# Plain f32 products for the prefix tiles of a conv + gated-linear-attention block, in place of three products of rounded halves

## The edit

The two large products of a prefix tile (projection and update) are single plain f32 matmuls that read xt and xn in the landing buffers. No halves of xt and xn are made, nor of the folded weights (`wk`) and the decayed keys (`e_kd`). A landing buffer that held an xt or xn tile is now loaded anew after PE's use of it (`through`), not after its split.

```diff
-BY_POOL = set(FIRST[1:] + EARLIER + GATES[2:] + WOUT[1::2] + ["ga0", "up0"] + [n for n in FFN if n[:2] == "dn"])
+DIRECT = set(EARLIER)
+SPLITS = [n for n in STREAM if n not in DIRECT]
+BY_POOL = set(FIRST[1:] + GATES[2:] + WOUT[1::2] + ["ga0", "up0"] + [n for n in FFN if n[:2] == "dn"])
...
-        wk_hi = r_wkh.put("wk_hi", [KD, KA], F32R)
+        wk = r_wkh.put("wk", [KD, KA])
...
-        wk_lo = r_wkl.put("wk_lo", [KD, KA], F32R)
-        yg_hi = r_wkl.restart().put("yg_hi", [HEADS, OWN], F32R)
+        yg_hi = r_wkl.put("yg_hi", [HEADS, OWN], F32R)
...
-        e_hi = r_wka.put("e_hi", [2, DK], F32R)
-        e_lo = r_wka.put("e_lo", [2, DK], F32R)
+        e_kd = r_wka.put("e_kd", [2, DK])
...
-                engine.wait_ge(split_lo_p, [n for n in STREAM if n in BY_POOL].index(name) + 1)
+                engine.wait_ge(split_lo_p, [n for n in SPLITS if n in BY_POOL].index(name) + 1)
...
-                engine.wait_ge(split_lo_v, [n for n in STREAM if n not in BY_POOL].index(name) + 1)
+                engine.wait_ge(split_lo_v, [n for n in SPLITS if n not in BY_POOL].index(name) + 1)
...
                 n = PLACE[name]
                 if n >= RAW:
-                    split(sp, STREAM[n - RAW])
+                    if STREAM[n - RAW] in DIRECT:
+                        through(sp, STREAM[n - RAW])
+                    else:
+                        split(sp, STREAM[n - RAW])
                 sp.dma_start(raw[:, n % RAW], source(name)).then_inc(loaded[n % RAW], 16)
...
-                if i + 1 < PT:
-                    second_part(f"xt{i + 1}")
...
                     pool.tensor_tensor(e_ksum[:], e_ksum[:], e_dec[:, j % 2], ALU.add).then_inc(es_p, 1)
-                if i < PT:
-                    second_part(f"xn{i}")
                 if i >= PT - 1:
...
                     act.wait_ge(wka_in, 16)
-                    wk_a.done(act.activation(wk_hi[:, k], wka[:, k], ACT.Copy, scale=mods["gain1"][:, k:k + 1]), f"hi{k}")
+                    wk_a.done(act.activation(wk[:, k], wka[:, k], ACT.Copy, scale=mods["gain1"][:, k:k + 1]), f"fold{k}")
...
                     earlier_gate(j)
-                for name in {PT - 1: [f"xn{i}"], PT: [], PT + 1: ["og3"]}.get(i, [f"xt{i + 1}"]):
-                    first_part(name)
+                if i == PT + 1:
+                    first_part("og3")
                 if 1 <= i <= PT:
...
                     if j >= 2:
-                        act.wait_ge(ev_lo, j - 1)
+                        act.wait_ge(e_s, j - 1)
                         act.wait_ge(es_p, j - 1)
                     act.activation(e_dec[:, j % 2], bank[2][:, 0:DK], ACT.Exp).then_inc(e_e, 1)
-                if i < PT - 1:
-                    first_part(f"xn{i}")
                 if 1 <= i <= PT:
...
                         through(act, f"xn{j - 2}")
-                    act.activation(e_hi[:, j % 2], e_dec[:, j % 2], ACT.Copy, scale=e_rstd[:, j:j + 1]).then_inc(e_h, 1)
+                    act.activation(e_kd[:, j % 2], e_dec[:, j % 2], ACT.Copy, scale=e_rstd[:, j:j + 1]).then_inc(e_s, 1)
...
-            def fold(k0, k1):
-                for k in range(k0, k1):
-                    wk_a.wait(dve, f"hi{k}")
-                    wk_v.done(dve.scalar_tensor_tensor(wk_lo[:, k], wka[:, k], mods["gain1"][:, k:k + 1],
-                                                       wk_hi[:, k].bitcast(F32), ALU.mult, ALU.subtract), f"lo{k}")
...
-                if 1 <= i <= PT:
-                    dve.wait_ge(e_h, j + 1)
-                    dve.wait_ge(ev_k, j + 1)
-                    if j >= 2:
-                        through(dve, f"xn{j - 2}")
-                    dve.scalar_tensor_tensor(e_lo[:, j % 2], e_dec[:, j % 2], e_rstd[:, j:j + 1], e_hi[:, j % 2].bitcast(F32),
-                                             ALU.mult, ALU.subtract).then_inc(ev_lo, 1)
...
+            def landed(name):
+                n = PLACE[name]
+                pe.wait_ge(loaded[n % RAW], 16 * (n // RAW + 1))
+                return n % RAW
             def free(ins, name):
...
             def earlier_project(i):
-                s = made(f"xt{i}")
+                s = landed(f"xt{i}")
                 b = bank[i % 2]
                 if i == 0:
-                    wk_v.wait(pe, f"lo{KD - 1}")
+                    wk_a.wait(pe, f"fold{KD - 1}")
                 if i >= 2:
                     ev_g.wait(pe, "min", i - 2)
...
                 c = [slice(k * P, (k + 1) * P) for k in range(KD)]
-                ins = three(b[:, 0:KA], [(hi[:, s, c[k]], lo[:, s, c[k]], wk_hi[:, k], wk_lo[:, k]) for k in range(KD)])
+                for k in range(KD):
+                    ins = pe.matmul(b[:, 0:KA], raw[:, s, c[k]], wk[:, k], start=k == 0, stop=k == KD - 1)
                 free(ins, f"xt{i}")
...
-                s = made(f"xn{i}")
-                pe.wait_ge(e_h, i + 1)
-                pe.wait_ge(ev_lo, i + 1)
+                s = landed(f"xn{i}")
+                pe.wait_ge(e_s, i + 1)
                 if i == 0:
...
-                    for n, (x_part, k_part) in enumerate(((hi, e_hi), (hi, e_lo), (lo, e_hi))):
-                        ins = pe.matmul(m_bank[k], x_part[:, s, c], k_part[:, i % 2], start=i == n == k % 2 == 0,
-                                        stop=i == PT - 1 and n == 2, skip_group_check=True)
+                    ins = pe.matmul(m_bank[k], raw[:, s, c], e_kd[:, i % 2], start=i == k % 2 == 0,
+                                    stop=i == PT - 1, skip_group_check=True)
                 return ins
...
             def row_sum(name, h, b):

```

More of the change, by code:

```diff
@@ L364, in build_program @@
         h_a = Line(sem("h_a"), [f"{s}{k}" for s in ("gain", "hi") for k in range(KD)])
-        wk_a = Line(sem("wk_a"), [f"hi{k}" for k in range(KD)])
-        wk_v = Line(sem("wk_v"), [f"lo{k}" for k in range(KD)])
+        wk_a = Line(sem("wk_a"), [f"fold{k}" for k in range(KD)])
         cb_p = Line(sem("cb_p"), ["cb"])
@@ L387, in build_program @@
         e_g = Line(sem("e_g"), ["abs", "exp", "ln"])
-        e_e, e_aT, e_h, e_gh = sem("e_exp"), sem("e_aT"), sem("e_kdhi"), sem("e_gatehi")
+        e_e, e_aT, e_s, e_gh = sem("e_exp"), sem("e_aT"), sem("e_scaled"), sem("e_gatehi")
         ev_g = Line(sem("ev_g"), ["min", "la"])
@@ L392, in build_program @@
         ev_k = sem("ev_k")
-        ev_lo, ep_gl = sem("ev_kdlo"), sem("ep_gatelo")
+        ep_gl = sem("ep_gatelo")
         CONV_STEPS = [1, 2, 5, 3]
@@ L522, in second_part @@
                 n = PLACE[name]
-                pool.wait_ge(split_hi, n + 1)
+                pool.wait_ge(split_hi, SPLITS.index(name) + 1)
                 pool.tensor_tensor(lo[:, n % SPLIT], raw[:, n % RAW], hi[:, n % SPLIT].bitcast(F32),
@@ L537, in _ @@
             for n, name in enumerate(FIRST):
-                if STREAM[n + AHEAD] in FIRST + ["xt0"]:
+                if STREAM[n + AHEAD] in FIRST:
                     second_part(STREAM[n + AHEAD])
@@ L901, in second_part @@
                 n = PLACE[name]
-                dve.wait_ge(split_hi, n + 1)
+                dve.wait_ge(split_hi, SPLITS.index(name) + 1)
                 dve.tensor_tensor(lo[:, n % SPLIT], raw[:, n % RAW], hi[:, n % SPLIT].bitcast(F32),
@@ L1077, in mask @@
                 set_v.done(dve.tensor_copy(to, of.rearrange("p (a w) -> p a w", a=1).to_broadcast([P, NM // w, w])), f"mask{l}")
-            beside = {0: shift_columns, 2: lambda: fold(0, 4), 3: lambda: (own_gate(), fold(4, KD), shift_products()),
+            beside = {0: shift_columns, 3: lambda: (own_gate(), shift_products()),
                       4: lambda: own_subtract(0, 2), 5: lambda: own_subtract(2, 4), 7: lambda: own_subtract(4, 6),
```

## What the kernel has to compute

```python
mod = (silu(c) @ w_ada + b_ada)                       # sh1, sc1, gt1, sh2, sc2, gt2
h = rms_norm(x, g_mix) * (1.0 + sc1) + sh1
cv, cg, q, k, v, og, a_low = split(h @ w_in)
y_conv = silu(layer_norm(causal_depthwise_conv(cv * sigmoid(cg), conv_w)))   # 31 taps
log_a = log_sigmoid(a_low @ w_a2 + b_a2) / 16.0
# per head: S_t = diag(exp(log_a_t)) S_(t-1) + k_t^T v_t,  o_t = q_t S_t
y_gla = rms_norm(o, gla_norm_g) * silu(og)
x = x + gt1 * (concat(y_conv, y_gla) @ w_out)
h = rms_norm(x, g_ffn) * (1.0 + sc2) + sh2
x = x + gt2 * ((silu(gate) * up) @ w_ffn_out)         # gate, up = split(h @ w_ffn_in), 2816 wide
y = rms_norm(x, g_final) * (1.0 + scf) + shf
```

## Where the time went without the edit

| what | value |
| --- | --- |
| time, median of 3 runs | 563.66 us (563.23 to 564.31) |
| the profiled execution: span of its slowest core, core 4 | 566.4 us (cores: 557.8 to 566.4) |
| PE, DVE, ACT, POOL busy | 476.8, 455.9, 273.9, 234.8 us |
| updates of the prefix tiles run | from 156.1 to 306.3 us |
| granted PE clock, slices 12 to 21 of 40 (156 to 297 us) | 6 to 8 tenths |
| fastest slice of the DMA, of all 40 | 358 GB/s |

### Profiler output for the unedited kernel

The page is one execution under the profiler, slowest core; times in us unless marked ns, Lnnn a source line. Parts: engine busy times, 40 slices in busy tenths (PEclk is TensorE's granted clock), DMA queues, the critical chain, the costliest instruction groups (busy, mean ns, idle before and its releaser), DMA issues.

```text
span 566.4 us, 9731 instructions; the slowest of 8 cores (557.8 to 566.4 us)
## 1 busy us (share of the span) xinstructions
PE 476.8 (84%) x2962; PEld 430.1 (76%) x2962; DVE 455.9 (80%) x538; ACT 273.9 (48%) x471; POOL 234.8 (41%) x125
## 2 busy tenths in 40 slices
PE   1727989957688988887798899889999999999991
PEld 0426989856577977776697777779999999999991
DVE  1787999976999799999969537677877886897567
ACT  1244684542455456545544663554444444435423
POOL 0156757603566465664543134243223223223223
PEclk9999998986786687878767879989999999999996
DMA  8999757174345546344232285168967995986501
GB/s 224 312 312 349 258 186 224 45 231 164 129 146 163 165 149 193 115 147 150 74 113 76 75 273 215 70 195 277 316 224 251 297 303 192 293 294 200 173 0 74
DMA packets 30147, 108.31 MB, mean 191 GB/s; under 512 B 3457, under 2 KB 4114, under 8 KB 29842
## 3 DMA queue, kind: packets, MB, share of 16 engines
q1 hardware_dynamic: 29106, 104.04, 56.7%
q10 hardware_dynamic: 992, 3.67, 2.0%
HBM read 106.64 MB, written 1.05 MB: 190 GB/s over the span
## 4 chain that ended last, share of the span: by engine, by line
PE 54%; DVE 17%; issue 12%; DMA 7%; ACT 5%; SPq 1%; DVEq 1%; POOLq 0%; ACTq 0%
PE bank L1715 21%; PE bank L1364 7%; PE bank L1366 7%; PE bank L1365 7%; DVE conv L1144 6%; DMA ada<-ada 4%; PE bank L1540 4%; DMA ada_sb<-ada 2%; DMA raw<-win 2%; PE bank L1515 1%; PE bank L1627 1%; DVE pacc L1068 1%; PE bank L1450 1%; DVE e_lo L1210 1%; DVE ql L1014 1%
## 5 line engine op out<-in xcount | busy, mean ns | idle before, releaser
L524 POOL TENSOR_TENSOR lo<-raw,hi 128x1024 fp32r<-128x1024 f32 x74 | 188.5, 2552 | 216.9 <-ACT hi L594 197.8
L594 ACT ACTIVATE hi<-raw 128x1024 fp32r<-128x1024 f32 x123 | 126.7, 1049 | 48.5 <-PE bank L1366 47.1
L1144 DVE SCALAR_TENSOR_TENSOR conv<-u,vecs_sb,conv 128x256 f32<-128x256 f32 x120 | 103.7, 913 | 0.0
L1715 PE MATMUL bank<-h_hi,hi 128*128 128x256 f32 x352 | 99.2, 282 | 3.1 <-DVE lo L903 2.5
L1715 PE MATMUL bank<-h_hi,lo 128*128 128x256 f32 x352 | 98.7, 280 | 0.0
L1715 PE MATMUL bank<-h_lo,hi 128*128 128x256 f32 x352 | 98.6, 280 | 0.0
L1308 DVE TENSOR_TENSOR act_lo<-af,act_hi 128x256 fp32r<-128x256 f32 x22 | 47.0, 2137 | 38.9 <-ACT act_hi L890 38.9
L1715 PEld LDWEIGHTS bank<-h_hi,hi 128*128 128x128 f32 x352 | 66.9, 190 | 4.8 <-issue 3.8
L903 DVE TENSOR_TENSOR lo<-raw,hi 128x1024 fp32r<-128x1024 f32 x49 | 62.6, 1311 | 8.4 <-ACT hi L594 8.4
L1715 PEld LDWEIGHTS bank<-h_lo,hi 128*128 128x128 f32 x352 | 67.3, 191 | 0.9
L1715 PEld LDWEIGHTS bank<-h_hi,lo 128*128 128x128 f32 x352 | 66.8, 190 | 0.0
(11 more groups left out here) (232 smaller groups left out, 1065.2 us busy)
## 6 DMA issues: line engine op xcount, KB each, us to landing
ada_sb<-ada SPq DMA_DIRECT2D x48, 512.0 KB, 5.2
raw<-wfi SPq DMA_DIRECT2D x44, 512.0 KB, 5.4
raw<-wfo SPq DMA_DIRECT2D x22, 512.0 KB, 5.6
raw<-win SPq DMA_DIRECT2D x21, 512.0 KB, 5.5
ada<-ada SPq DMA_DIRECT2D x16, 512.0 KB, 7.7
raw<-xt SPq DMA_DIRECT2D x14, 512.0 KB, 4.2
raw<-xn SPq DMA_DIRECT2D x14, 512.0 KB, 3.9
raw<-wout SPq DMA_DIRECT2D x8, 512.0 KB, 3.9
```

What stands on the lines that cost most here:

```text
L524: pool.tensor_tensor(lo[:, n % SPLIT], raw[:, n % RAW], hi[:, n % SPLIT].bitcast(F32), ALU.subtract).then_inc(split_lo_p, 1)
L594: act.activation(hi[:, n % SPLIT], raw[:, n % RAW], ACT.Copy).then_inc(split_hi, 1)
L1144: ins = dve.scalar_tensor_tensor(conv[:, j], u[:, j, k:k + OWN], tap, conv[:, j], ALU.mult, ALU.add)
L1715: ins = pe.matmul(bank[f % 3][:, o:o + OWN], w_part[:, s, c], h_part[:, k], start=o == k == n == 0, stop=k == KD - 1 and n == 2, skip_grou ...
```

## Timing with the edit

Change in run time: +17.4%.

The changed kernel takes 662.44 us (median of 4 runs, 661.54 to 662.61), the kernel before beside it 563.47 us (563.23 to 564.31): 1.174 times as long, 95% interval 1.173 to 1.176, or 99 us more. The profiled execution took 662.45 us, and its slowest core, core 2, spans 660.9 us. In some executions of the experiments further down one die ran at a lower clock than the other; the times and ratios told here are those of the other executions.

What follows compares the result with a forecast made beforehand. The prediction took a serial chain behind late-freed landing buffers to set prefix rounds at 18.7 us: 11 x 7.5 = 82 us more, about 12 given back, so 563.7 + 70 = 634 us, range 603 to 668.

Steps and rivals of the forecast that it cites:

- the mechanism: Prefix stage: TensorE's use frees the five landing buffers, so a serial chain runs from update(i-2), 16.6 us before ada and clock.
- the rounds in which it acts: Prefix stage: the chain holds in rounds 2 to 12, 11 x 7.5 = 82 us.
- nearly 2 slower: Prefix tile: plain f32 projection and update take about 3.7 and 3.5 us, nearly 2 us more than before.
- VectorE set the round before and no longer does: Prefix tile: VectorE set the 11.2 us period; without GpSimd beside it, it should no longer do so.
- The late load makes a serial chain in rounds 2 to 12: Rounds 2 to 12: late xn(i+1) delays square, e_at, gate, projection and update; 11 x 7.5 = 82 us more.
- shorter rounds at the ends and a shorter start: Rounds outside 2 to 12 and the start: they give back about 12 us.
- The terms of the round: Prefix round: chain terms from the end of update(i-2) sum to 16.6 us, with ada and clock 18.7 us.
- transfers, with a matrix of ada: Chain start: two transfers, 3.9 and about 1.5 us, plus a matrix of ada in eight rounds, 1.1 us on average.
- square to e_at: Chain on ScalarE: from the square of xn(i+1) to e_at, 1.8 us.
- turn and decays: Chain, between the halves of the update: 1.1 us.
- the clock, by an estimate: TensorE idles some 8 us per round; its clock, 6 to 8 tenths already, costs perhaps 1 us more.
- The other side: Prefix stage: if loads stay ahead, a tile costs TensorE's 9 us or so, 533 us in all; faster 0.06.

## Review

### Why the forecast of slower held, and why it was 28 us short

The forecast was 634 us (603 to 668), and 662.4 was measured. The direction, the mechanism and the rounds in which it acts were right; one term of the round was mis-sized.

**The main cause is that the five landing buffers of x tiles come free only after TensorE's use.** The loads of a round then wait for the end of an update. ScalarE works in program order and squares the loaded xn before it copies e_at, the gate product's input, and the projection and the next update stand behind that product. With nothing but that release put into the kernel before, it took 648.5 us, 83 more than the kernel before on the same chip (565.6); with the plain products and a release as early as before (by a ScalarE copy of each landed tile) it took 529.3 us, 36 less. Together they make 99 more. The two single effects do not add up. While all engines wait for a load, the relief that the products bring to VectorE and GpSimd is worth nothing, and with the late release in both the products added 14 us (662.4 for 648.5), some 1.7 a round, where the forecast had put them nearly 2 slower.

**VectorE set the round before and no longer does: right.** The table by stretches, one round of each kernel (stretch and length, busy time of each engine with its instructions, granted clock, DMA share, GB/s). The kernel before:

```profile
223.28:234.50 11.22, 8.89 (x55) 7.78 (x56) 11.22 (x15) 6.08 (x14) 6.65 (x4) 0.81 0.49 143
```

The changed kernel:

```profile
265.09:285.58 20.49, 11.68 (x39) 8.77 (x39) 6.10 (x13) 4.34 (x11) 1.41 (x2) 0.75 0.21 77
```

The plain products with copies that free the buffers early:

```profile
209.37:217.90 8.53, 8.53 (x41) 6.82 (x40) 6.19 (x14) 6.09 (x14) 1.42 (x2) 1.00 0.59 185
```

Third come VectorE's numbers: busy for all of 11.22 us before, 6.10 after. The first number is PE's: it fills the round in the last kernel, at a granted clock of 1.00, and leaves 8.81 of 20.49 us idle in the changed one. VectorE's relief came almost all from GpSimd's subtractions: a convolution step took 478 ns in the median and up to 2615 before (2.60 us at 229.37 us, beside a subtraction of 2.56 us from 229.13 on), and 472 to 484 ns in the changed kernel, where GpSimd subtracts no halves of x tiles. The Trainium skill ("SBUF — State Buffer", section "Who interferes with whom") says that a VectorE instruction with two SBUF inputs contends with a GpSimd instruction that reads SBUF; these durations agree with it.

**The late load makes a serial chain in rounds 2 to 12: right.** From the end of the update in round 2 (157.1 us) to that in round 13 (384.7) eleven rounds took 227.6 us, 20.7 each. Before, the same eleven took 126.3 us (159.83 to 286.16), 11.5 each. That is 101 us more, where 82 had been forecast; shorter rounds at the ends and a shorter start gave back 7 of it in the profile (660.9 for 566.4 us), where 12 had been forecast. A regular gap of this kind is what the Trainium skill ("Perfetto Trace Analysis", section "Optimization Strategy") calls consistent bubbles: they can mean that there isn't enough memory for the next tile, and it names the buffer count. The trace agrees on the gaps: 97.9 us of PE's waits stand ahead of twelve gate products. The count of buffers is five in both kernels, though; what changed is when they come free.

**The terms of the round: one failed.** The forecast added up the chain from the end of one update to the end of the next. Forecast and measured (265.09 to 285.58 us), in us:

| term | forecast | measured |
| --- | --- | --- |
| transfers, with a matrix of ada | 6.5 | 6.5 |
| square to e_at | 1.8 | 1.8 |
| e_at | 0.3 | 0.4 |
| gate product | 0.8 | 1.2 |
| projection | 3.7 | 6.5 |
| update | 3.5 | 3.5 |
| turn and decays | 1.1 | 0.6 |
| the clock, by an estimate | 1 | in gate and projection |
| sum | 18.7 | 20.5 |

The 1.5 us for a further transfer in the first term had been worked out from 358 GB/s as the page's best slice; the best slice there is 349 GB/s, which gives 1.5 us too. A matrix of ada went ahead of xn in nine of the eleven rounds, where the forecast had eight.

The step that failed is that TensorE's clock "costs perhaps 1 more". Gate and projection took 1.19 + 6.46 = 7.65 us behind a gap of 8.81 us; with unread products in that gap they took 0.67 + 3.86 = 4.53 us, the granted clock of a round was 1.00 in place of 0.75, the round fell to 17.3 us and the kernel to 640.0. So the gap cost 3.1 us of clock a round. These are the stretches of the gate product, the projection, and the update with turn and decays in the changed kernel, in the columns of the rows above:

```profile
273.83:275.01 1.18, 1.18 (x3) 0.53 (x3) 0.84 (x2) 0.38 (x2) 0.00 (x0) 0.50 0.00 0
275.01:281.47 6.46, 6.46 (x18) 4.98 (x18) 2.78 (x6) 1.91 (x5) 1.41 (x2) 0.60 0.00 0
281.47:285.00 3.53, 3.53 (x20) 3.12 (x20) 2.48 (x6) 0.00 (x0) 0.00 (x0) 1.00 0.00 0
```

The granted clock was 0.50 (the lower level, 1.2 GHz) in the gate product, 0.60 in the projection, which began at the lower level and ended at the full one, and 1.00 (2.4 GHz) in the update. Eleven rounds of 2.0 us more than forecast are 22 of the 28 us that were missing. A kernel that waits for a load pays twice: the wait, and the slow products behind it. The price could have been read ahead of the change: in the kernel before, the same gate product took 1.22 us at a granted clock of 0.50 and 0.81 us (at 228.34 us) at 0.81.

```profile
183.40 1.22 PE L1527 MATMUL bank<-a_sb,e_at 17*128 17x256 f32 x2
```

**The other side was priced right and judged right.** The forecast gave 533 us for the case that the loads stay ahead of the chain, at some 9 us a tile; with copies that free the buffers it was 529.3 us, at 8.5. The change as made could not reach it, as its loads didn't stay ahead.

**What is not settled.** Moving ScalarE's square of xn one round later brought 65 us back (596.7 and 598.3 us), and loading the matrices of w_ada a round earlier on top of it another 10 (587.6 us). Both leave the release late, and both stay slower than before. More landing buffers weren't tried. Nor is it known why one of the filled gaps, with 1.88 us of idle time left, still had a projection of 5.62 us behind it, where another with the same 1.88 us had 3.94.

### What to carry to other kernels

When a copy or a split between a landing buffer and its use is taken out, the buffer is held for longer, so count again, with the new releaser, how many tiles the ring keeps ahead: put back alone, the copy here turned 99 us of loss into 36 us of gain. An engine that works in program order hands a late load on to all that stands behind the first use of it (here e_at behind a square, or e_la behind a sum), and an in-order queue hands it on to all loads behind it. Price the work behind a new gap at the lower clock, by rows of the trace that stand behind a gap.

### What the runs showed of the hardware

TensorE's clock behind a gap, by rows of the timeline with the same eight plain products of 272 columns: 3.83 us without a gap, 3.93 with 2.05 us of idle time ahead of the gate product, 6.41 with 4.73 us and 6.53 with 8.81 us; behind 1.88 us it was 3.94 us in one round and 5.62 in another. Eight products of 272 columns at four passes are 3.63 us at 2.4 GHz and 7.25 at 1.2 GHz, by an estimate. The granted clock was 0.61 and 0.60 in the two longest, so they ran at the lower level for about four fifths of their time. Of an update, four products of 256 columns take 1.73 us at a granted clock of 1.00. With the square later they took 3.43 us behind 5.43 us of idle time, at 0.50; with the matrices of w_ada a round earlier as well, 2.61 us behind 3.25 us of idle time, at 0.69, though PE had worked at the full level right ahead of that gap. For the four passes, the Trainium skill ("FP8 and Floating Point Precision", section "TensorE Precision Notes") says that true FP32 takes four passes through the array; the 3.68 us that the eight products take in the chain without a gap agree with it.
